# Context's output projection by halves of 512 tokens, and the latents' projection ahead of the up-projection

### What does this kernel compute?

```python
def even_mixer(h, w_in, q_g, k_g, w_out, ctx_kv):
    ...
        attn = block_attention(q, keys, vals)
    out = jnp.concatenate([fourier_mix(f), attn], axis=-1) @ w_out
    return out, k, v

def post_norm_residual(x, out, gate, g, b):
    return layer_norm(DEEPNORM_ALPHA * x + gate[:, None, :] * out, g, b)

def conv_ffn(h, w_up, conv_w, w_down):
    u = conv3_centred(h @ w_up, conv_w)
    a, g = jnp.split(u, 2, axis=-1)
    return (jax.nn.silu(g) * a) @ w_down

    # in reference(), l = 0
        xp = post_norm_residual(xp, op, g1_p, ln_g[l, 0], ln_b[l, 0])
        xs = post_norm_residual(xs, os_, g1_s, ln_g[l, 0], ln_b[l, 0])
        fp = conv_ffn(modulate(xp, sh2_p, sc2_p), w_up[l], conv_f[l], w_down[l])
```

### What was edited?

The order of the 128 products changes from `d` first to half first: the 64 of tokens 0 to 511 are placed in units 1 to 38, the 64 of tokens 512 to 1023 in units 45 to 83; 8 at the start of a job, 2 in every odd unit. The modulation's parts stand at two fixed units of each job. Residual sum, squares, statistics and root are done for each half behind its products; VectorE applies the first half's norm inside the attention, and the second half's norm (17 steps) mostly beside the latents' output projection, with ScalarE making the scaled output and the next input from it. The square of the mean moves from ScalarE to VectorE. Context's `w_out` has a place of its own (where `fS` lay), loaded once the Fourier mixer is through, and leaves the five slots. The values' accumulator stays in one PSUM pair for all jobs. The latents' output projection is put ahead of context's up-projection; the latents' own norm then runs beside that up-projection.

```diff
-    order += out(0, 0)
     order += [(("ada", 1, s), ("ada", 1, s)) for s in range(16)]
-    order += up(0, 0) + out(0, 1) + down(0, 0) + up(0, 1) + down(0, 1)
+    order += out(0, 1) + up(0, 0) + down(0, 0) + up(0, 1) + down(0, 1)
...
-ADA1_AT = {6: 0, 14: 1, 22: 2, 30: 3, 38: 4, 46: 5, 52: 6, 56: 7, 60: 8, 62: 9, 64: 10, 68: 11, 72: 12, 74: 13, 78: 14,
-           85: 15}
+ADA1_AT = {12 * j + 4 + 4 * i: 2 * j + i for j in range(8) for i in range(2)}
+HALVES = ((1, 38), (45, 83))
 
 
 def output_steps():
 
...
+    span, done, g = {u: (0, 0, 0) for u in range(UNITS)}, {}, 0
+    for half, (u0, u1) in enumerate(HALVES):
+        end = 64 * half + 64
+        for u in range(u0, u1 + 1):
+            a = min(end, g + (4 if u % 12 == 0 else 0))
+            b = min(end, a + (4 if u % 12 == 0 else 2 * (u % 2)))
+            if u == u1:
+                b = end
+            span[u] = (g, a, b)
+            for n in range(g, b):
+                if n % 8 == 7:
+                    done[half, n % 64 // 8] = u
+            g = b
+    assert g == 128
     return span, done
 
 
 OUT_SPAN, OUT_DONE = output_steps()
-OUT_END = OUT_DONE[7, 1]
+OUT_END = [OUT_DONE[t, 7] for t in range(2)]
...
+    def wo_first(g):
+        return ACTR[:, 2048 * g:2048 * (g + 1)]
...
-    def value_bank(jb):
-        return 6 if jb == 6 else 4
+    VALUES = 4
...
-                d, t, kc = g // 16, g % 16 // 8, g % 8
+                t, d, kc = g // 64, g % 64 // 8, g % 8
                 if kc == 0:
-                    claim([6 + t], ("z" if t else "zh", 0, 0, "mix", 0, d))
+                    claim([6 + d % 2], ("z", 0, 0, "mix", 0, d) if t else ("zh", d))
...
-                    if 0 < jb < 6:
+                    if jb > 0:
                         turn_back(1, jb - 1)
                     output_part(g1, g2)
-                    claim([value_bank(jb), value_bank(jb) + 1], ("attn", 1, jb))
+                    claim([VALUES, VALUES + 1], ("attn", 1, jb))
                     raw = 0
                     values_sample(u)
                 else:
                     values_sample(u)
                     output_part(g0, g2)
                 if u in ADA1_AT:
-                    ada_mms(1, ADA1_AT[u], bank(value_bank(u // 12))[:, 300 + 6 * raw:306 + 6 * raw], False)
+                    ada_mms(1, ADA1_AT[u], bank(VALUES)[:, 300 + 6 * raw:306 + 6 * raw], False)
                     raw += 1
-                if u >= 72 and u % 12 == 3:
-                    turn_back(1, u // 12 - 1)
-                if u in (OUT_END + 5, OUT_END + 8):
-                    stats_half(0 if u == OUT_END + 5 else 1)
+                for t in range(2):
+                    if u == OUT_END[t] + 4:
+                        stats_half(t)
...
-                            pe.wait_ge("h", l, h, "mix", 0, k)
+                            pe.wait_ge(*(("hh", k) if (l, h, t) == (0, 0, 0) else ("h", l, h, "mix", 0, k)))
...
         attention_sample()
+        project(0, 1, "mix", 8, 1)
         ffn_up(0, 0)
-        project(0, 1, "mix", 8, 1)
         project(0, 0, "ffn", NHC, 2)
         ffn_up(0, 1)
...
+        def square_half(t, d):
+
+            nonlocal summed
             K = NORMS[0]
...
+            if d == 0 and t == 0:
+                for ev in MIXED:
+                    act.wait_ge(*ev)
+            act.wait_ge(*(("z",) + K + (d,) if t else ("zh", d)))
+            if d > 1:
+                act.wait_ge(*(("sacc",) + K + (max(d - 2, 1),) if t else ("sacch", max(d - 2, 1))))
+            activate(zsq[d % 2][:, 512 * t:512 * t + 512], xs_[0][:, d, 512 * t:512 * t + 512], AF.Square).then_inc(
+                *C.inc("act_done", *(("zsq",) + K + (d,) if t else ("zsqh", d))))
...
+        def scale_half():
+
+            K = NORMS[0]
+            act.wait_ge("dv", 0)
+            for d in range(8):
+                xs = xs_[0][:, d, 512:1024]
+                act.wait_ge("n", *K, d)
+                activate(hh[0][:, d, 512:1024], xs, AF.Identity, scale=dvs(0, 0, LGA, d),
+                         bias=dvs(0, 0, LBA, d)).then_inc(*C.inc("act_done", "h", *K, d))
+                yield
+                act.wait_ge("h", *K, d)
+                activate(xs, xs, AF.Identity, scale=vslice("lng", d, 1), bias=vslice("lnb", d, 1)).then_inc(
+                    *C.inc("act_done", "y", *K, d))
...
+                        if u == OUT_DONE[t, d] + 2:
+                            square_half(t, d)
+                    if u == OUT_END[t] + 7:
+                        root_half(t)
...
-        ffn_up(0, 0, None)
-        norm = project(0, 1, "mix", None)
-        norm = project(0, 0, "ffn", norm)
+        norm = project(0, 1, "mix", scale_half())
+        ffn_up(0, 0, norm)
+        norm = project(0, 0, "ffn", None)
...
+        def norm_half(t):
 
             K = NORMS[0]
...
-
+            rs, nm = rstd_sb[:, 512 * t:512 * t + 512], nmr_sb[:, 512 * t:512 * t + 512]
+            dve.wait_ge("rstdh", t)
+            dve.wait_ge("dv", 0)
+            tt(nm, nm, rs, ALU.mult).then_inc(*C.inc("dve_done", "nmrh", t))
+            yield
             for d in range(8):
-                xs = xs_[0][:, d, :]
-                dve.wait_ge("h", *NORMS[0], d)
-                ts(xs, xs, vslice("lng", d, 1), vslice("lnb", d, 1), ALU.mult, ALU.add).then_inc(
-                    *C.inc("dve_done", "y", *NORMS[0], d))
+                xs = xs_[0][:, d, 512 * t:512 * t + 512]
+                tt(xs, xs, rs, ALU.mult).then_inc(*C.inc("dve_done", "xrh", t, d))
                 yield
+                dve.wait_ge("nmrh", t)
+                dve.wait_ge("xrh", t, d)
+                n = ("n",) + K + (d,) if t else ("nh", d)
+                tt(xs, xs, nm, ALU.add).then_inc(*C.inc("dve_done", *n))
+                yield
+                if t == 0:
+                    dve.wait_ge(*n)
+                    ts(hh[0][:, d, 0:512], xs, dvs(0, 0, LGA, d), dvs(0, 0, LBA, d), ALU.mult, ALU.add).then_inc(
+                        *C.inc("dve_done", "hh", d))
+                    dve.wait_ge("hh", d)
+                    ts(xs, xs, vslice("lng", d, 1), vslice("lnb", d, 1), ALU.mult, ALU.add).then_inc(
+                        *C.inc("dve_done", "yh", d))
+                    yield
...
+            norms = [norm_half(t) for t in range(2)]
             for u in range(UNITS):
-                if u % 12 == 0 and 0 < u < 72:
+                if u % 12 == 0 and u > 0:
                     put_back(1, u // 12 - 1)
-                if u >= 72 and u % 12 == 4:
-                    put_back(1, u // 12 - 1)
...
+                for t in range(2):
+                    for d in range(8):
+                        if u == OUT_DONE[t, d] + 1:
+                            output_half(t, d)
+                            if d > 0:
+                                sum_half(t, d)
+                    if u == OUT_END[t] + 3:
+                        squares_half(t)
+                    if u == OUT_END[t] + 5:
+                        variance_half(t)
+                    if u > OUT_END[t] + 8 and u % 12 < 11:
+                        step(norms[t])
                 if u % 12 == 11:
                     normalise(1, u // 12)
+            drain(norms[0])
             put_back(1, 7)
+            return norms[1]
...
-        attention_sample()
+        norm = attention_sample()
+        norm = project(0, 1, "mix", norm, ("st", *NORMS[0]))
+        ffn_up(0, 0, norm)
         modulation_next()
-        ffn_up(0, 0, scale_first())
-        norm = project(0, 1, "mix", None, ("act", 0, 0, 20))
-        norm = project(0, 0, "ffn", norm, ("zab", 0, 1, "mix", 0))
+        norm = project(0, 0, "ffn", None, ("act", 0, 0, 20))
...
+        pool.wait_ge("bd", 1, 3, 1)
+        for g in range(4):
+            pool.e.dma_start(out=wo_first(g), in_=w_out[0, g]).then_inc(*C.inc("wo%d_in" % g, "w", "wo", 0, 0, g))
         pool.wait_ge("q16k", 1, 7)
         for u in range(UNITS):
             weights("o", 1, u)
-            for d in range(1, 7):
-                if u == OUT_DONE[d, 1] + 3:
-                    square_sum(0, 0, "mix", 0, d, T)
+            for t in range(2):
+                for d in range(1, 7):
+                    if u == OUT_DONE[t, d] + 3:
+                        square_sum_half(t, d)
+        project(0, 1, "mix", ("sab", *NORMS[0]))
         ffn_up(0, 0)
-        project(0, 1, "mix", ("act", 0, 0, 20))
-        project(0, 0, "ffn", ("sab", 0, 1, "mix", 0))
+        project(0, 0, "ffn", ("act", 0, 0, 20))
         ffn_up(0, 1)
```

More of the change, by code:

```diff
@@ L329, in st_out @@
             return bank(4 + b), bank(6 + b)
-        if (l, h, which) == (0, 0, "mix"):
-            return bank(6), bank(7)
         return pair(2), pair(3)
-    def value_bank(jb):
-        return 6 if jb == 6 else 4
+    VALUES = 4
     names = list(ENGINES) + ["vec_in", "cbf_in", "rope_in", "dftp_in", "dftc_in", "dfts_in", "ck_in", "cv_in"]
@@ L341, in emit @@
     names += ["y1%dh_out" % c for c in range(8)]
+    names += ["wo%d_in" % g for g in range(4)]
```

(118 more changed lines are left out.)

### Where does the old version spend its time?

How to read it: one execution, slowest core, us unless ns; L and a number is a source line. 1 busy time by engine, 2 the same in 40 slices (tenths; PEclk the granted TensorE clock), 3 DMA queues, 4 the chain that set the end, 5 groups by cost and what they waited for, 6 DMA issues and landing times.

```text
span 1546.6 us, 21824 instructions; the slowest of 8 cores (1541.8 to 1546.6 us)
## 1 busy us (share of the span) xinstructions
PE 1427.4 (92%) x8144; PEld 668.7 (43%) x8144; DVE 1044.5 (68%) x1078; ACT 656.7 (42%) x724; POOL 482.2 (31%) x379
## 2 busy tenths in 40 slices
PE   0577979899999999999999999999999999999994
PEld 0234544454444444444444444444444444444442
DVE  0126863377877777999723876977998525999547
ACT  0234478884444332555411433324555313444323
POOL 1013712212443623344422004004444322344431
PEclk9989999969999999999999999999999999999997
DMA  9965527796444543444544425434444533555693
GB/s 184 221 165 101 105 36 111 109 158 153 80 76 74 94 84 55 69 82 74 102 77 82 76 41 103 75 55 69 82 70 84 97 65 63 113 111 114 110 172 109
DMA packets 39767, 150.77 MB, mean 97 GB/s; under 512 B 5360, under 2 KB 7920, under 8 KB 39408
## 3 DMA queue, kind: packets, MB, share of 16 engines
q0 software_dynamic: 29584, 124.14, 47.5%
q1 hardware_dynamic: 10080, 25.24, 5.2%
HBM read 264.05 MB, written 9.44 MB: 177 GB/s over the span
## 4 chain that ended last, share of the span: by engine, by line
PE 84%; DVE 5%; DMA 3%; ACT 3%; SPq 3%; issue 2%; DVEq 0%; ACTq 0%
PE psall L376 84%; DMA x<-xT 3%; SPq L1642 3%; DVE convr L1051 2%; ACT x L805 1%; ACT convr L805 1%; DVE convr L1160 1%; DVE x L1051 1%; DVE convr L1060 0%; PE psall L664 0%; DVE x L1054 0%; DVE h L1060 0%; DVE actr L1051 0%; DVE x L1060 0%; DVE actr L1060 0%
## 5 line engine op out<-in xcount | busy, mean ns | idle before, releaser
L376 PE MATMUL psall<-h,slot 128*128 128x512 bf16 x3840 | 843.7, 380 | 1.7 <-DVE x L1054 1.7
L376 PEld LDWEIGHTS psall<-h,slot 128*128 128x128 bf16 x3840 | 373.4, 98 | 446.5 <-issue 6.8
L1054 DVE SCALAR_TENSOR_TENSOR convr<-psall,vec,convr 128x1023 f32<-128x1023 f32 (+1 forms) x352 | 447.1, 1279 | 70.1 <-ACT convr L805 51.1
L376 PE MATMUL psall<-actr,slot 128*128 128x512 bf16 x1664 | 360.8, 379 | 2.4 <-DVE x L1054 2.4
L805 ACT ACTIVATE convr<-psall,vec 128x1024 f32<-128x1024 f32 x176 | 196.1, 1114 | 296.5 <-POOL actr L1538 170.7
L376 PEld LDWEIGHTS psall<-actr,slot 128*128 128x128 bf16 x1664 | 162.7, 98 | 199.2 <-issue 3.4
L1054 DVE SCALAR_TENSOR_TENSOR x<-psall,dv,x 128x1024 f32<-128x1024 f32 (+1 forms) x80 | 85.1, 1068 | 210.6 <-PE psall L376 210.5
L1538 POOL TENSOR_TENSOR actr<-convr 128x1024 bf16<-128x1024 f32 x88 | 208.4, 2369 | 9.6 <-ACT convr L805 5.9
L805 ACT ACTIVATE convr<-x 128x1024 f32<-128x1024 f32 (+1 forms) x72 | 69.2, 962 | 275.7 <-DVE x L1054 267.4
L1529 POOL DMA_DIRECT2D slot<-w_up x88 | 50.9, 578 | 385.1 <-PE psall L376 378.8
L1051 DVE TENSOR_TENSOR x<-x,rstd 128x1024 f32<-128x1024 f32 (+1 forms) x144 | 168.0, 1173 | 3.6
(11 more groups left out here) (76 smaller groups left out, 661.9 us busy)
## 6 DMA issues: line engine op xcount, KB each, us to landing
slot<-w_up POOLq DMA_DIRECT2D x88, 512.0 KB, 5.2
slot<-w_down POOLq DMA_DIRECT2D x40, 704.0 KB, 7.1
slot<-w_ada POOLq DMA_DIRECT2D x32, 768.0 KB, 10.1
x<-xT SPq DMA_DIRECT2D x24, 512.0 KB, 29.9
slot<-w_conv POOLq DMA_DIRECT2D x16, 768.0 KB, 7.6
slot<-w_out POOLq DMA_DIRECT2D x16, 512.0 KB, 5.2
yT<-x SPq DMA_DIRECT2D x8, 512.0 KB, 2.7
yT<-x SPq DMA_DIRECT2D x16, 256.0 KB, 2.0
```

Of the source, the lines that this page charges most:

```text
L376: return pe.e.matmul(*a, **k)
L1054: return dve.e.scalar_tensor_tensor(out=out, in0=in0, scalar=scalar, in1=in1, op0=op0, op1=op1)
```

### How fast was the old version?

| | before |
|---|---|
| time, median of 3 runs | 1547.34 us (1547.16 to 1547.94) |
| the profiled execution: its own time | 1548.18 us |
| the profiled execution: span of the slowest core | 1546.6 us |
| spans of the eight cores | 1541.8 to 1546.6 us |
| TensorE busy | 1427.4 us, 92% |
| VectorE busy | 1044.5 us, 68% |
| ScalarE busy | 656.7 us, 42% |
| GpSimd busy | 482.2 us, 31% |
| share of TensorE in the chain that ended last | 84% |
| latents' attention, first scores to first up-projection product | 220.45 to 354.3 us |

### What happened to the run time?

Change in run time: +1.1%.

The changed kernel took 1564.99 us (median of 4 runs, 1561.79 to 1566.62) where the kernel before took 1547.34 (median of 3): the ratio is 1.0111, with a 95% interval of 1.0097 to 1.0125. It is slower by about 17 us.

The account below looks back on a forecast made before the run. In the attention, TensorE was taken to bound jobs with context's products, ScalarE's exponentials the rest. 1547.3 - 11 (attention) + 2 (projection stalls) gave about 1538.5 us, range 1531 to 1545.

Parts of the forecast that it names:

- a gain of 11 us in the attention: Latents' attention: 98 us for 77 units with products, about 21 for 19 without, ends 4; 123 us instead of 134.
- 2 us lost in the projection: Latents' projection: stalls left after two PSUM pairs absorb most of VectorE's extra time per d, put at 2 us.
- Fewer waits at units that carry a square: Attention jobs with products: fewer waits at units holding a square save another half microsecond a job.
- from 17.7 to 15.3 us: Attention job with products: 20 products instead of about 29 take 2.0 us off TensorE, fewer waits another half.
- The products run at the low clock: Attention's second half: clock falls in the gap, stays low, some 10 us more; 1551 us; slower by over 0.2% given 0.06.
- 4.4 us or more: Latents' projection: VectorE's time for each d, against 3.5 us for TensorE's 16 products of 217 ns.
- half of 1.22 us for a half-width step: Latents' projection: each of three half-width norm steps per d on VectorE takes half of 1.22 us.
- Everything behind is TensorE at full width: After the latents' projection: TensorE works at full width as before, and all of it only moves earlier.
- The reload of the latents' input: Just before the latents' projection: the input is loaded again, which may cost a little; no size given.
- its 12 units at some 13 us and 4 us for both ends of the attention: Attention: the 19 units without products take about 21 us and the ends 4, within 123 us.

### Why was the prediction wrong?

**The main cause.** The forecast was 1538.5 us, a gain of 11 us in the attention against 2 us lost in the projection; measured were 1564.99 us. The changed kernel is slower by 1.1% because two in-order engines were given work at the wrong place, not because there was more of it. Beside the latents' projection VectorE's norm steps were held by GpSimd's sums of squares: with those sums cut to 16 columns the kernel was 1.0065 times the one before instead of 1.0111, about 7 us. In the attention ScalarE, in order, stood before the squares for the norm's statistics, whose residual sums were not there yet: with the squares two units later, and nothing else changed, it was 1.0040, about 11 us. With the squares later and the rest of the norm ahead of the projection, all work kept, it was 0.9997 (0.9973 to 1.0021).

**"Fewer waits at units that carry a square": the step that failed most.** The forecast cut a job from 17.7 to 15.3 us, half a microsecond of it for fewer such waits, and the attention from 134 to 123 us; it measured 138.5 in the median of the cores and 144.2 on the slowest. The 15.3 us were near the truth where the clock stayed at 1.00, 14.8 to 16.4 us, and nearer with the squares two units later, where four of the eight jobs took 14.4 to 15.2 us on every core. But halves do not halve a wait. Each square waits for the latest of several things ahead of it on VectorE, and there are now 16 squares: ScalarE's idle time before them went from 8.7 to 20.0 us instead of down. The forecast gave these waits a gain and put no time on them, though the row of the squares before showed 8.7 us of idle time beside 8.5 us of work.

**"The products run at the low clock": in part.** The strongest rival of the forecast let the clock fall in the gap between the halves, where TensorE has only scores and values, and stay low through much of the second half, for 10 us more. The fall came: the job with the gap had a mean granted clock of 0.77 to 0.92 on all eight cores and took 18.1 to 19.9 us. It did not stay low: the next job had 0.97 to 1.00 and took 16.0 to 16.2 us. Other falls came in jobs full of products, behind the waits at the start of a job. On the slowest core TensorE waited 0.97 and 0.67 us there, ran at half clock behind it, and that job took 19.0 us; on another core it waited 0.97 and 0.66 us in the same place, kept 1.00, and the job took 16.4 us. So the clock's price is about 2.6 us in such a job. It is also why the eight cores differ by 7.6 us in the attention: the two jobs that had 1.00 on every core took the same time on all, within 0.02 us. In part the falls are a consequence of the waits: with the squares two units later the third and the sixth job, which had fallen to 0.77 to 0.91 on some cores or on all, had 1.00 on every core, and the cores lay within 2.4 us. Why one core fell and another did not behind equal waits is not shown.

**"4.4 us or more" for each d beside the projection, and 2 us of stalls.** The direction was right and the size wrong: VectorE took 6.6 us for each d against TensorE's 3.5 us, and the way from the attention to the down-projection grew by 9.9 us. On the slowest core TensorE's waits for VectorE there, 7.4 us, and 16 products at a granted clock of 0.69, 1.6 us, make up most of it. The forecast took half of 1.22 us for a half-width step. That nearly holds where GpSimd is idle: 14 steps took 9.87 us. Where GpSimd sums, three steps took 4.04 us, against 2.08 with the sums cut, and three steps of 16 columns took 2.52 us, ending when GpSimd's 2.35 us were over: one of them alone took 2.17 us, the two others 0.17. So three steps that meet a sum take about 2 us more than their own work, however few columns they have.

The Trainium skill, "SBUF — State Buffer", in "SBUF: two separate sides", states this as a rule: a VectorE instruction with two inputs in SBUF and a GpSimd instruction that reads SBUF exclude each other, and the one that comes second "fully blocks" until the other is over. The traces agree: the norm steps have both inputs in SBUF and were held for the rest of a 2.35 us sum, while the residual sum, which reads one input from PSUM, kept its 1.28 us where it lay beside one (with the norm steps cut to 16 columns, at 384.90 us beside a sum from 384.98 to 387.34). The trace of before had a sign of it: the full-width sums beside GpSimd's took 1.23 to 1.74 us in the projection, with slack to hide it.

**"Everything behind is TensorE at full width".** This held. The up-projection has the same products after the change, and no stall of it shows; from the first product of the down-projection to the end a core took 1010.6 to 1010.9 us before and 1009.8 to 1010.0 after. The reload of the latents' input, which the forecast feared a little, cost nothing that can be seen: the projection's first residual sum was released by TensorE's products, and with GpSimd's sums cut the same reload ran beside a projection 7.1 us shorter.

**What stays open.** With the squares later the attention takes 131.6 us and not 123. ScalarE still waits 13.2 us for scores there (on one core), the job with the gap takes 17.7 to 19.1 us, the job in which VectorE applies the first half's norm takes 18.0 us and keeps VectorE 15.9 us busy, and the last job, without any projection product, takes 17.9 to 18.4 us; the forecast had counted its 12 units at some 13 us and 4 us for both ends of the attention. Which of these holds the remaining 9 us was only read from the trace, not tried. Nor was it tried what keeps the way to the down-projection 5.3 us longer than before with the norm ahead of the projection; TensorE's one wait for a residual sum, about 3.5 us, is the largest part of it.

### What carries over to other kernels?

Before work of a fixed size is split into halves and spread, count the waits on in-order engines and not only the busy time: a half-size instruction can wait as long as a whole one, and everything behind it on its queue, here the exponentials, waits with it. Before VectorE work is put beside GpSimd work, look whether the VectorE step has two inputs in SBUF and GpSimd reads SBUF too; then a short step costs what is left of the other engine's instruction, and doing the steps in a block where GpSimd is idle was 5 us cheaper with the same work. When a stage gets faster than its neighbours can feed it, read what its clock does behind each short wait, core by core, since the slowest core sets the time.

### What did the runs show of the hardware?

VectorE's tensor-tensor steps on 16 columns took 0.2 us each with GpSimd idle (four in 0.81 us) and 2.5 us for three beside a GpSimd sum of 2.35 us, of which one step took 2.17 us; GpSimd's own sum went from 2.35 to 2.84 us where VectorE's steps were half-width instead. The granted clock fell to half on some cores and not on others at the same place of the same program, behind waits that agreed within 0.01 us, so cores that do the same work lay 7.6 us apart at the end of one stage.
